# Norm squares in bf16 in free rows of h, feed-forward sums of squares behind the pooling sums, pooling groups from the widest on

## What was changed

The squares of these norms are now written in bf16 to the rows of h that their normalised result will take: all mixer norms of layer 0, the mixer norm of tile 4 in the other layers, and the feed-forward norms of tiles 0 to 2 in all layers. GpSimd reads them from there (the first three norms of layer 0 still go to TensorE directly); the others still alternate between the two f32 buffers. The waits that guard h stand in a function of their own, `h_taken`, that ScalarE now also calls before it writes squares. The pooling groups run from window 16 down to window 2 in all engines; each of the two inputs gets a sum buffer of its own, in which the shifted sums are made in place, each step moved by its shift. The window sums on GpSimd are those of the groups 2, 1, 0, and the feed-forward norm's sum comes behind them, in tile 4 also behind the weight loads. A wait of ScalarE before the feed-forward squares in the odd layers, for the two f32 buffers, goes.

```diff
@@ -359,12 +359,37 @@
 
     V_TILE, Z_TILE = {0: 3, 2: 4}, {0: 4, 2: 3}
 
-    def first_square(which, j, k):
-
-        return (DSQ if on_dve(j, k) else SQ), (0, which, j, k)
-
-    def on_dve(j, k):
-        return j == 0 and k % 2 == 1
+    def in_h(l, which, j):
+
+        return (l, which, j) in FIRST or which == "mix" and (l == 0 or j == NT - 1) or which == "ffn" and j < 3
+
+    def on_pe(l, which, j):
+
+        return in_h(l, which, j) and ((l, which, j) in FIRST)
+
+    def on_dve(l, which, j, k):
+
+        return l == 0 and which != "ffn" and j == 0 and k % 2 == 1
+
+    def square_of(l, which, j, k):
+        return (DSQ if on_dve(l, which, j, k) else SQ), (l, which, j, k)
+
+    def h_taken(w, l, which, j):
+
+        if which == "ffn":
+            w.wait_ge(GRP, (l, "U", j, 3) if l % 2 == 0 else (l, "Db", j, 3))
+        elif which == "fin":
+            w.wait_ge(GRP, (l, "1", 3, j, 7))
+        elif which == "mix" and l > 0:
+            w.wait_ge(GRP, (l - 1, "1", 3, j, 7))
+        elif (l, which, j) == (0, "mix", 4):
+            w.wait_ge(GRP, (0, "Zx", 0, 3))
+
+        if which == "mix" and l in V_TILE:
+            if j == V_TILE[l]:
+                w.wait_ge(OV, (l, 1))
+            if j == Z_TILE[l]:
+                w.wait_ge(ZO, (l, 0))
 
     def h_free(j):
         c0 = span(j, 0)[0]
@@ -403,6 +428,12 @@
         if l % 2 == 0:
             return j + 2 if j in (1, 2) else None
         return j + 3 if j < 2 else None
+
+
+    ZORDER = (3, 2, 1, 0)
+
+    def zq(g):
+        return (3 - g) % 2
 
     def vgroups(l, j):
 
...
@@ -728,9 +759,10 @@
             for k in ks:
                 ev = x_event(l, which, k, j)
                 ready = [(XUP, ev)] if ev is not None else [(XEIN, 0)] if which == "xe" else [(XIN[j], j)]
-                if (l, which, j) in FIRST:
-                    if not on_dve(j, k):
-                        w.wait_ge(*((XIN0B, 0) if (which, j) == ("mix", 0) and k >= 4 else ready[0]))
+                if in_h(l, which, j):
+                    if not on_dve(l, which, j, k):
+                        h_taken(w, l, which, j)
+                        w.wait_ge(*((XIN0B, 0) if (l, which, j) == (0, "mix", 0) and k >= 4 else ready[0]))
                         act.activation(out=hs(k, c0, n), in_=xs(k, c0, n), func=AF.Square).then_inc(*SQ.inc((l, which, j, k)))
                     continue
                 square((l, which, j, k), (sums_of(l, which, j), (l, which, j, max(k, 1))), xs(k, c0, n), n, ready)
@@ -778,15 +810,15 @@
                 rstd(l, "ffn", j - 3)
             if j >= 2:
                 squares(l, "ffn", j - 2, range(KC))
-            for g in range(4):
+            for g in ZORDER:
                 b = bank[(l, "Z", j, g)]
-                q = g % 2
+                q = zq(g)
                 w.wait_ge(GRP, (l, "Z", j, g))
 
-                if g >= 2:
-                    w.wait_ge(DMX, (l, "pooled", j, g - 2))
+                if g < 2:
+                    w.wait_ge(DMX, (l, "pooled", j, g + 2))
                 elif j > 0:
-                    w.wait_ge(DMX, (l, "pooled", j - 1, g + 2))
+                    w.wait_ge(DMX, (l, "pooled", j - 1, g - 2))
                 if j > 0:
                     act.activation(out=ZEXT(q, 15, 512), in_=PS(b), func=AF.Copy).then_inc(*AEV.inc((l, "z", j, g)))
                     continue
...
@@ -958,9 +990,6 @@
                     rstd(l, "ffn", j - 3)
                 tap0(2)
             tap0(3)
-            if j == 2:
-
-                w.wait_ge(GRP, (l, "W1", "mm", NT - 1, KC - 1))
             if j >= 2:
                 squares(l, "ffn", j - 2, range(KC))
 
...
@@ -1145,19 +1162,16 @@
 
                 W = zext_cols(l, j)
                 w.wait_ge(AEV, (l, "z", j, 3))
+                w.wait_ge(DMX, (l, "zhist", j, 3))
+                if j > 0:
+                    w.wait_ge(DMX, (l, "pooled", j - 1, 1))
                 for step in range(4):
-                    src, sh, lo = win_step(3, step)
+                    sh, lo = win_step(3, step)
+                    at = lo - win_at(3, step)
                     if step > 0:
                         w.wait_ge(DMX, (l, "win", j, 3, step - 1))
-                    else:
-                        w.wait_ge(DMX, (l, "zhist", j, 3))
-                    if step == 0:
-                        w.wait_ge(DMX, (l, "pooled", j, 1))
-                    if step == 1:
-                        w.wait_ge(DMX, (l, "pooled", j, 2))
-                    s_ap = (lambda a, n_: ZEXT(1, a, n_)) if step == 0 else (lambda a, n_: WIN(src, a, n_))
-                    dve.tensor_tensor(out=WIN(win_buf(3, step), lo, W - lo), in0=s_ap(lo, W - lo), in1=s_ap(lo - sh, W - lo),
-                                      op=ALU.add).then_inc(*DMX.inc((l, "win", j, 3, step)))
+                    in0, in1 = (ZEXT(0, lo, W - lo), ZEXT(0, lo - sh, W - lo)) if step == 0 else (WIN(0, at + sh, W - lo), WIN(0, at, W - lo))
+                    dve.tensor_tensor(out=WIN(0, at, W - lo), in0=in0, in1=in1, op=ALU.add).then_inc(*DMX.inc((l, "win", j, 3, step)))
 
 
             for gi in range(ng):
...
@@ -1190,13 +1204,13 @@
                 norm(l, "mix", mix_norm_of(l, j))
             if j > 0:
                 add_x(l, ("W",), j - 1, range(4, 8))
-            for g in range(4):
+            for g in ZORDER:
                 zsave(g)
                 if g == 3:
                     windows3()
                 pooled(g)
-                if g < 2:
-                    hist(g + 2)
+                if g >= 2:
+                    hist(g - 2)
             if j == 0:
                 for v, wd in ((0, 128), (1, 64)):
                     b = bank[(l, "rowsum", v)]
@@ -1466,14 +1480,14 @@
     def zext_cols(l, j):
         return 527 if j > 0 else 491 if l == 0 else 363
 
-    def win_buf(g, step):
-
-        return (((0,), (1, 0), (1, 0, 1), (0, 1, 0, 1))[g])[step]
+    def win_at(g, step):
+
+        return (2 << step) - 2
 
     def win_step(g, step):
 
         ww, sh = 2 << g, 1 << step
-        return (win_buf(g, step - 1) if step > 0 else None), sh, 15 - (ww - 2 * sh)
+        return sh, 15 - (ww - 2 * sh)
 
     def pool_prog(pool, w):
         sums = []
@@ -1538,8 +1552,12 @@
             return terms
 
         def norm(l, which, j):
-            n = norm_span(l, which, j)[1]
-            presum((l, which, j), n, sq_terms(n, [(l, which, j, k) for k in range(KC)]), (l, which, "sq", j))
+            if on_pe(l, which, j):
+                return
+            c0, n = norm_span(l, which, j)
+            keys = [(l, which, j, k) for k in range(KC)]
+            terms = [(hs(k, c0, n), (SQ, key)) for k, key in enumerate(keys)] if in_h(l, which, j) else sq_terms(n, keys)
+            presum((l, which, j), n, terms, (l, which, "sq", j))
 
         def ln_sum(l, what, j):
             n = conv_cols(l, j)
@@ -1551,28 +1569,21 @@
 
         def windows(l, j, g):
             W = zext_cols(l, j)
-            q = g % 2
+            q = zq(g)
             w.wait_ge(AEV, (l, "z", j, g))
             w.wait_ge(DMX, (l, "zhist", j, g))
+
+            if g < 2:
+                w.wait_ge(DMX, (l, "pooled", j, g + 2))
+            elif j > 0:
+                w.wait_ge(DMX, (l, "pooled", j - 1, g - 2))
             for step in range(g + 1):
-                src, sh, lo = win_step(g, step)
+                sh, lo = win_step(g, step)
+                at = lo - win_at(g, step)
                 if step > 0:
                     w.wait_ge(WINS, (l, j, g, step - 1))
-                elif g > 0:
-                    w.wait_ge(WINS, (l, j, g - 1, g - 1))
-
-                if step == 0 and g >= 2:
-                    w.wait_ge(DMX, (l, "pooled", j, g - 2))
-                elif step == 0 and j > 0:
-                    w.wait_ge(DMX, (l, "pooled", j - 1, 3))
-                if step == 1:
-                    w.wait_ge(DMX, (l, "pooled", j, g - 1))
-                out = WIN(win_buf(g, step), lo, W - lo)
-                if step == 0:
-                    in0, in1 = ZEXT(q, lo, W - lo), ZEXT(q, lo - sh, W - lo)
-                else:
-                    in0, in1 = WIN(src, lo, W - lo), WIN(src, lo - sh, W - lo)
-                pool.tensor_tensor(out=out, in0=in0, in1=in1, op=ALU.add).then_inc(*WINS.inc((l, j, g, step)))
+                in0, in1 = (ZEXT(q, lo, W - lo), ZEXT(q, lo - sh, W - lo)) if step == 0 else (WIN(q, at + sh, W - lo), WIN(q, at, W - lo))
+                pool.tensor_tensor(out=WIN(q, at, W - lo), in0=in0, in1=in1, op=ALU.add).then_inc(*WINS.inc((l, j, g, step)))
 
         def load_x(j):
             c0, n = span(j, 0)
@@ -1588,16 +1599,16 @@
         def even(l, j):
             if j > 0 and mix_norm_of(l, j) is not None and (l, j) != (2, 1):
                 norm(l, "mix", mix_norm_of(l, j))
-            if j >= 2:
-                norm(l, "ffn", j - 2)
             if j == NT - 1:
                 load()
-            for g in range(3):
+            for g in ZORDER[1:]:
                 windows(l, j, g)
```

(48 more changed lines are left out.)

## What the kernel has to compute

```python
def rms_norm(x, g):                       # over the 1024 channels of a row
    return x * lax.rsqrt(jnp.mean(x * x, axis=-1, keepdims=True) + EPS) * g

def multiscale_pool(xb_ext, pos0):        # four groups of 128 channels, windows 2, 4, 8, 16
    for g, w in enumerate(POOL_WINDOWS):
        outs.append((sum of the last w rows) / min(w, pos + 1))
    return jnp.concatenate(outs, axis=-1) - xb_ext[:, POOL_HIST:]

def even_mixer(h, ...):
    z = h @ w_in                          # 1024 -> u 512, v 512, pooling input 512
    a = jax.nn.gelu(z[..., :2 * A_WIDTH])
    u, v = a[..., :A_WIDTH], layer_norm(a[..., A_WIDTH:], ...)
    ya = chunk_gating(u, v, a_w_s, a_b_s)
    yb = (multiscale_pool(...) per group @ b_pool_w) * b_scale
    return jnp.concatenate([ya, yb], axis=-1) @ w_out

for layer in range(4):
    h = rms_norm(x, norm_mix_g[layer])
    x = x + (even_mixer(h) if layer % 2 == 0 else odd_mixer(h))   # odd: width-31 and width-3 convolutions
    h = rms_norm(x, norm_ffn_g[layer])
    x = x + jnp.square(jax.nn.relu(h @ w_ff1[layer])) @ w_ff2[layer]
return rms_norm(x, final_norm_g), ...
```

## Where the time went without the edit

| | before |
|---|---|
| time, median of 3 runs | 3201.0 us (3200.09 to 3201.88) |
| profiled execution, its own time | 3200.02 us |
| its span on the slowest core (core 7) | 3198.5 us (cores 3182.7 to 3198.5) |
| TensorE (PE) busy | 3016.9 us, 94% |
| VectorE (DVE) busy | 1615.2 us, 51% |
| ScalarE (ACT) busy | 962.3 us, 30% |
| GpSimd (POOL) busy | 604.3 us, 19% |
| granted TensorE clock, core 7 | 0.977 |

### One profiled run, no edit

How to read it: one execution, slowest core, us unless ns; L and a number is a source line. 1 busy time by engine, 2 the same in 40 slices (tenths; PEclk the granted TensorE clock), 3 DMA queues, 4 the chain that set the end, 5 groups by cost and what they waited for, 6 DMA issues and landing times.

```text
span 3198.5 us, 46386 instructions; the slowest of 8 cores (3182.7 to 3198.5 us)
## 1 busy us (share of the span) xinstructions
PE 3016.9 (94%) x15855; PEld 1438.7 (45%) x15855; DVE 1615.2 (51%) x2760; ACT 962.3 (30%) x1634; POOL 604.3 (19%) x537
## 2 busy tenths in 40 slices
PE   6888999999898999999998999999988999999996
PEld 2334444444334444444443444454543445455453
DVE  5765433335455754343466664333444567443345
ACT  4443211123453331111333431111235433121123
POOL 2453000012331320000233330000223214000013
PEclk8999999999899999999999999999999999999998
DMA  9105123031533113031130042131143403113102
GB/s 218 14 1 80 19 35 53 1 53 20 119 98 52 27 27 53 1 53 27 27 64 8 12 69 35 19 53 27 27 76 107 92 14 53 27 27 53 19 22 106
DMA packets 115009, 151.13 MB, mean 47 GB/s; under 512 B 21344, under 2 KB 81632, under 8 KB 114528
## 3 DMA queue, kind: packets, MB, share of 16 engines
q0 software_dynamic: 78448, 103.14, 20.3%
q1 hardware_dynamic: 36336, 45.03, 4.8%
HBM read 227.20 MB, written 17.02 MB: 76 GB/s over the span
## 4 chain that ended last, share of the span: by engine, by line
PE 81%; DVE 5%; POOL 4%; DMA 4%; issue 3%; ACT 3%; another core or an unknown queue 0%; DVEq 0%; POOLq 0%; ACTq 0%; SPq 0%
PE ps L685 32%; PE ps L669 32%; PE ps L496 9%; PE ps L577 3%; POOL acc L1528 2%; PE ps L565 2%; PE ps L588 1%; DVE h_sb L1048 1%; DMA ws<-cscr 1%; PE ps L507 1%; DMA ring<-w_in_even 1%; DMA cscr<-ws 1%; POOL ws L1575 1%; ACT sqb L724 1%; DVE ws L1159 0%
## 5 line engine op out<-in xcount | busy, mean ns | idle before, releaser
L669 PE MATMUL ps<-h_sb,ring 128*128 128x512 bf16 (+4 forms) x5120 | 1049.0, 366 | 9.4 <-DVE ws L1432 3.7
L685 PE MATMUL ps<-ws,ring 128*128 128x512 bf16 (+4 forms) x5120 | 1043.0, 364 | 0.0
L1064 DVE TENSOR_TENSOR x_sb<-ps,x_sb 128x512 f32<-128x512 f32 (+4 forms) x880 | 518.2, 647 | 720.2 <-PE ps L685 687.1
L980 ACT ACTIVATE ws<-ps 128x512 f32<-128x512 f32 (+4 forms) x640 | 362.6, 568 | 1396.4 <-PE ps L669 1285.1
L669 PEld LDWEIGHTS ps<-h_sb,ring 128*128 128x128 bf16 x5120 | 502.7, 98 | 542.8 <-issue 16.0
L685 PEld LDWEIGHTS ps<-ws,ring 128*128 128x128 bf16 x5120 | 500.8, 98 | 529.8
L1432 DVE TENSOR_TENSOR ws<-ws 128x512 bf16<-128x512 f32 (+4 forms) x640 | 409.3, 654 | 452.4 <-ACT ws L980 451.3
L496 PE MATMUL ps<-h_sb,ring 128*128 128x512 bf16 (+6 forms) x2240 | 486.2, 376 | 44.9 <-DVE x_sb L1064 21.8
L496 PEld LDWEIGHTS ps<-h_sb,ring 128*128 128x128 bf16 x2240 | 221.0, 100 | 300.3 <-issue 87.8
L1503 POOL DMA_DIRECT2D ring<-w_ff x64 | 52.7, 824 | 1437.9 <-PE ps L669 1199.9
L1528 POOL TENSOR_TENSOR acc<-acc,sqb 128x512 f32<-128x512 f32 (+4 forms) x225 | 278.1, 1236 | 78.3 <-ACT sqb L724 53.4
(11 more groups left out here) (122 smaller groups left out, 1192.1 us busy)
## 6 DMA issues: line engine op xcount, KB each, us to landing
ring<-w_ff POOLq DMA_DIRECT2D x64, 1024.0 KB, 10.1
ws<-cscr SPq DMA_DIRECT2D x40, 543.0 KB, 4.6
ring<-w_in_odd POOLq DMA_DIRECT2D x10, 1024.0 KB, 13.6
yT<-ws SPq DMA_DIRECT2D x32, 256.0 KB, 2.1
ring<-w_in_even POOLq DMA_DIRECT2D x6, 1024.0 KB, 13.2
x_sb<-xin POOLq DMA_DIRECT2D x3, 2048.0 KB, 55.7
cscr<-ws SPq DMA_DIRECT2D x40, 136.0 KB
ring<-w_out_even POOLq DMA_DIRECT2D x4, 1024.0 KB, 28.8
```

The costliest lines, as they stand in the source:

```text
L669: ins = pe.matmul(PS(b, n), lhsT=RA(s, k, c % 4), rhs=hs(k, c0, n), start=(k == 0), stop=(k == KC - 1))
L685: ins = pe.matmul(PS(bs[o - o0], n), lhsT=RB(s, k % 4, o), rhs=ACTB(k, n), start=(k == 0), stop=(k == KC - 1))
L980: act.activation(out=RT(q, n), in_=PS(bank[(l, "1", p, j, c)], n), func=AF.Relu).then_inc(*AEV.inc((l, "relu", p, j, c)))
L1064: dve.tensor_tensor(out=xs(o, c0, n), in0=PS(bank[(l, *name, "mm", j, o)], n), in1=xs(o, c0, n), op=ALU.add).then_inc(*XUP.inc((l, *name, ...
```

## On the chip

The edit saved 0.86% of the run time.

Against the kernel before on the same chip the time is 0.9914 of what it was, with a 95% interval of 0.9896 to 0.9932: some 27.5 us of 3201.0, so about 3173.5 us. Some executions of any of these kernels take several per cent longer at a lower granted clock, and the times here leave them out. The profiled execution took 3171.98 us (before: 3200.02); its slowest core has a span of 3170.4 us (before: 3198.5), and its cores lie between 3162.7 and 3170.4 us (before: 3182.7 and 3198.5). TensorE is busy 2985.7 us, 94%; VectorE 1638.0, 52%; ScalarE 953.2, 30%; GpSimd 602.4, 19%.

The account below looks back on a forecast made before the run. The prediction took TensorE (94% busy) to bound the kernel. Pooled results -11, gelus -4, residual adds -5, clock -5 and +3 given back made -22 us: likeliest 3179 us, range 3158 to 3200.

Parts of the forecast that it names:

- the pooled results: Even layers' mixer: with the widest group first, TensorE's 14.0 us of waits on pooling nearly all go, -11 us.
- ScalarE's release: Squares in h no longer hold ScalarE back; gelus come some 2 us earlier per tile, their 6.6 us wait loses 4.
- The residual adds: TensorE's 21.8 us wait on these adds, behind the mixer norm in VectorE's queue, loses a quarter, -5 us.
- The clock: Mixer stretches of layers 0 and 2: fewer gaps return some granted clock, -5 us.
- Given back: Delayed mixer norm sum in layer 0, and tile 2's sum behind the weight loads, together cost +3 us.
- The delayed mixer norm of layer 0's tile 4: Feed-forward sums delay the next mixer norm's sum once in layer 0; part of the +3 us.
- The feed-forward sum feared at this place: Tile 2's sum, behind the weight loads, may keep TensorE waiting at the feed-forward's start; part of the +3 us.

## Afterwards

### Why the prediction was right in sum and wrong in its parts

**The outcome and its main cause.** A gain of 22 us was forecast; the ratio of 0.9914 (0.9896 to 0.9932) is 27.5 us. The main cause is that the squares of the norms are written in bf16 to rows of their own in h: that part alone gave 0.9937 (0.9912 to 0.9962), some 20 us. Before, ScalarE wrote them to two buffers in turn and could go no faster than GpSimd added them up. In tile 3 of layer 0 eight squares took from 178.9 to 193.1 us, and the copies of the pooling input, which stand behind them in ScalarE's queue, came out late; with rows of h the eight take 4.25 us and ScalarE is early. How much of the 20 us is the rows and how much the smaller type stays open. bf16 squares in the same two buffers took 0.9996 of the time, but there 30 of 56 cores had a granted clock of 0.963 to 0.974; the 26 cores at 0.978 or more were 15.7 us shorter than the kernel before at a like clock, where squares in h were 17.5 us shorter. The rows do count: on two such cores the first feed-forward product of layer 0 comes 3 to 4 us sooner with bf16 in the two buffers, and 9 to 11 us sooner with squares in h.

**The step that failed: the pooled results.** The largest term was 11 us for TensorE's waits on the pooled results (14.0 us before), to be won by running the widest group first. These waits did vanish, but the new pooling order alone gave 0.9995: TensorE's waits on ScalarE's copies of the pooling input grew from 4.7 to 13.7 us, and a wait of 6.7 us came up at the start of the feed-forward. The wait named in the profile was the last of several that end close together; the prediction took its whole length as a gain. On top of squares in h, with the feed-forward sum still ahead of the window sums, the pooling order again brought nothing clear (0.9941 with it, 0.9937 without). It pays only together with the sum behind, as told below.

**The term that was mis-sized: ScalarE's release.** It was put at 4 us, from the gelus' wait of 6.6 us. That wait hardly moved (6.1 after). Squares in h alone were worth some 20 us. Part of that is that what ScalarE does next in its queue had been late too: the gelus behind the mixer norm's squares and the copies behind the feed-forward squares. The mixer squares in h alone gave 0.9976, 7.7 us (12.1 us on the cores at a granted clock of 0.976 or more, of 17.5); the share of the feed-forward squares was not run alone. Another part, which the prediction put at nothing, is that GpSimd adds bf16 squares faster (1129 in place of 1236 ns a sum). The prediction read the size from TensorE's row for one line. ScalarE's own row, 215.8 us of waits on GpSimd, would not have given it either: with bf16 squares in the two buffers it stayed at 216.4.

**The residual adds: forecast 5 us, and for the wrong reason.** Their wait fell from 21.8 to 11.0 us. The cause is the place of the feed-forward sum on GpSimd. Where it ran beside VectorE's mixer norm, the eight products of that norm took 11.02 us (layer 0) and 9.14 us (layer 2); with the sum moved behind the window sums they take 5.38 in both. With the sum put back ahead, and all else as changed, the wait is 20.0 us and the kernel takes 0.9941 of the time before (0.9914 with the sum behind). The Trainium skill, SBUF — State Buffer, section "SBUF: two separate sides", says that VectorE with two SBUF inputs and a GpSimd operation that reads SBUF exclude each other for a whole instruction on a shared pair of ports. By that the trace agrees: both operations read two tensors from SBUF, and eight products take 11.02 us together with the sums and 5.38 alone. The conflict was moved and not removed: behind the window sums the same sum now runs beside a later run of eight products, which takes 10.90 us in layer 0 and 10.91 in layer 2 in place of 5.38. There it lies for the most part under TensorE's wait for the feed-forward weights.

**The parts depend on each other.** With the feed-forward sum behind the window sums, the widest group first takes 0.9914 of the time before and the narrowest first 0.9966 (0.9948 to 0.9985): some 17 us, and these two intervals don't overlap. With the sum ahead, the order of the groups changes nothing clear (0.9941 and 0.9937). Put the other way, the sum's new place gained about 9 us with the widest group first (0.9941 to 0.9914; 3 us by the mean of the cores) and lost about 9 with the narrowest first (0.9937 to 0.9966; 10 us by the mean). In the latter TensorE waited 16.5 us on pooled results and 6.45 and 6.92 us on tile 2's feed-forward sum at the start of the feed-forward stretches. The intervals behind these last two differences overlap; the traces' waits are the firmer ground.

**The clock: forecast 5 us, found about 10 in the pieces compared.** Pieces of work that began right after a wait of TensorE ran at a lower granted clock. Five of them, picked where a wait went or shrank, with the same matmuls to within one each, took 58.6 us before and 48.1 after. Two of the five, the projections of tile 2 and the V projection of tile 4 in layer 0, before and then after (stretch, length, busy us of the engines, granted clock, DMA share, GB/s):

```profile
142.50:159.00 16.50, 16.50 (x66) 6.88 (x68) 7.14 (x15) 5.36 (x8) 6.76 (x6) 0.84 0.00 1
...
208.20:217.00 8.80, 8.80 (x34) 3.68 (x34) 7.79 (x13) 2.48 (x4) 0.00 (x0) 0.81 0.00 0
```

```profile
136.10:150.10 14.00, 13.94 (x66) 6.24 (x68) 11.08 (x16) 5.25 (x8) 8.83 (x7) 1.00 0.00 1
...
192.70:199.80 7.10, 7.10 (x33) 3.29 (x34) 6.26 (x9) 3.27 (x6) 6.17 (x5) 1.00 0.00 1
```

At 1.00 (2.4 GHz) a matmul of 512 columns takes about 379 ns; in the stretches at 0.84 and 0.81 some take 631 to 634 (1.2 GHz). Ahead of the first TensorE had waited 7.50 us before and 1.55 after, ahead of the second 3.53 and 0.39. Removing a wait here returned more than its own length. Where a wait came up, the reverse holds: in layer 2 the 32 products behind the new wait for weights took 6.45 us in place of 4.08.

**Given back: forecast 3 us.** The delayed mixer norm of layer 0's tile 4 is there and small (1.15 us on the sum, 0.78 on the adds behind it). What was not foreseen: TensorE now reaches the feed-forward weights before they land, 7.7 us in layer 0 and 6.7 in layer 2 (1.5 us in all before). The load is issued once the last window sum is done, and took 16.8 us from there. The feed-forward sum feared at this place is hidden under that wait. In the odd layers the wait on the rows shifted through DRAM rose from 24.1 to 33.6 us; why was not tested.

### What to carry to other kernels

Where one engine feeds another through two buffers, look at what stands behind the producer in its own queue: here a change worth some 20 us left the wait on that producer, in the engine that bounds the kernel, almost where it was (6.6 to 6.1 us). When a change has two sides, as rows and type here, and one of them alone seems to bring nothing, look at the granted clock of every core first: a gain of 15.7 us stood behind a ratio of 0.9996. A wait that ends last in a chain of near ties is not a gain until the next one is known; the change of order that removed it was worth nothing by itself, and some 17 us with squares in h and the sum behind. And place a GpSimd sum where VectorE has nothing with two SBUF inputs on the path.

### What the runs showed of the hardware

VectorE and GpSimd got in each other's way in two manners. In tile 2 of layer 0 they took turns: eight products on VectorE in 11.02 us, and beside them five of GpSimd's sums of 128x416 in 7.10 (with squares in h, five such sums of f32 squares in another norm took 5.3). In tile 3 VectorE's eight products went through in 5.38 us, and one GpSimd sum of usually 1.27 us took 5.47. A GpSimd sum of an f32 and a bf16 tile of 128x512 took 1.16 us (median) where one of two f32 tiles took 1.27.
